# Neighbourhood attention of a two-block model: value panels first, and the q and k projection panels inside the loop over groups

**Trace summary.** The page is one execution under the profiler, slowest core; times in us unless marked ns, Lnnn a source line. Parts: engine busy times, 40 slices in busy tenths (PEclk is TensorE's granted clock), DMA queues, the critical chain, the costliest instruction groups (busy, mean ns, idle before and its releaser), DMA issues.

```text
span 3107.7 us, 48774 instructions
## 1 busy us (share of the span) xinstructions
PE 3051.3 (98%) x17714; PEld 2594.2 (83%) x17714; DVE 1880.8 (61%) x3622; ACT 1272.3 (41%) x2142; POOL 204.7 (7%) x350
## 2 busy tenths in 40 slices
PE   9999999999999999999999999999999999999999
PEld 7677899975779998888888888888888888786999
DVE  5555656654567576555676556755557555656554
ACT  4546565343665643222332452322223222336443
POOL 0000000000000010000010000011110111023000
PEclk9999999999999999999999999999999999999999
DMA  5222356622225573444453114445554555462454
GB/s 181 83 76 81 124 174 196 215 95 75 82 89 173 185 238 129 145 148 143 136 190 109 55 62 138 130 150 151 155 161 135 155 158 156 152 178 62 150 182 156
DMA packets 122711, 431.18 MB, mean 139 GB/s; under 512 B 16176, under 2 KB 19504, under 8 KB 122048
## 3 DMA queue, kind: packets, MB, share of 16 engines
q1 hardware_dynamic: 93776, 336.28, 33.0%
q0 software_dynamic: 26880, 86.47, 10.1%
q10 hardware_dynamic: 1904, 6.36, 0.5%
HBM read 427.99 MB, written 8.85 MB: 141 GB/s over the span
## 4 chain that ended last, share of the span: by engine, by line
PE 66%; DVE 1%; ACT 1%; DMA 1%; issue 0%; DVEq 0%; SPq 0%; ACTq 0%
PE ps L429 18%; PE ps L430 18%; PE ps L431 18%; PE ps L510 1%; PE ps L512 1%; PE ps L511 1%; PE ps L922 1%; PE ps L460 1%; PE ps L465 1%; PE ps L461 1%; PE ps L898 1%; PE ps L525 1%; DMA raw<-in_panels 1%; PE ps L981 0%; PE ps L924 0%; PE ps L960 0%
## 5 line engine op out<-in xcount | busy, mean ns | idle before, releaser
L1005 ACT ACTIVATE whi<-raw 128x1024 fp32r<-128x1024 f32 x632 | 668.5, 1058 | 1367.6 <-PE ps L431 854.0
L1576 DVE TENSOR_TENSOR wlo<-raw,whi 128x1024 fp32r<-128x1024 f32 x632 | 773.2, 1224 | 704.3 <-ACT whi L1005 669.7
L429 PE MATMUL ps<-xhi,whi 128*128 128x512 f32 (+2 forms) x2792 | 942.8, 338 | 7.4 <-DVE wlo L1576 7.0
L431 PE MATMUL ps<-xhi,wlo 128*128 128x512 f32 (+2 forms) x2792 | 930.8, 333 | 0.0
L430 PE MATMUL ps<-xlo,whi 128*128 128x512 f32 (+2 forms) x2792 | 930.0, 333 | 0.0
L429 PEld LDWEIGHTS ps<-xhi,whi 128*128 128x128 f32 x2792 | 527.8, 189 | 75.5 <-issue 17.6
L430 PEld LDWEIGHTS ps<-xlo,whi 128*128 128x128 f32 x2792 | 527.8, 189 | 51.2 <-issue 1.0
L431 PEld LDWEIGHTS ps<-xhi,wlo 128*128 128x128 f32 x2792 | 527.9, 189 | 49.6
L387 POOL DMA_DIRECT2D modraw<-in_mod x288 | 155.0, 538 | 2598.1 <-DVE modsum L1683 2414.8
L429 PE MATMUL ps<-ghi,whi 128*128 128x512 f32 (+1 forms) x704 | 255.2, 362 | 0.0
L430 PE MATMUL ps<-glo,whi 128*128 128x512 f32 (+1 forms) x704 | 255.2, 362 | 0.0
(11 more groups left out here) (361 smaller groups left out, 4307.7 us busy)
## 6 DMA issues: line engine op xcount, KB each, us to landing
raw<-in_panels SPq DMA_DIRECT2D x632, 512.0 KB, 3.4
modraw<-in_mod POOLq DMA_DIRECT2D x288, 256.0 KB, 3.0
bias_by_column<-in_rpb POOLq DMA_DIRECT2D x16, 476.2 KB, 8.8
bia<-bias_by_column POOLq DMA_DIRECT2D x32, 96.0 KB, 2.7
rtab<-in_rtab ACTq DMA_DIRECT2D x2, 1312.0 KB, 6.9
wuq<-in_wuq ACTq DMA_DIRECT2D x2, 768.0 KB, 6.5
con<-in_con SPq DMA_DIRECT2D x1, 1345.5 KB, 11.6
h<-in_x SPq DMA_DIRECT2D x1, 1088.0 KB, 6.5
```

The costliest lines, as they stand in the source:

```text
L429: pe.matmul(out, w_hi, x_hi, start=start, stop=False)
L431: return pe.matmul(out, w_lo, x_hi, start=False, stop=stop)
L1005: act.activation(whi[:, s * PW:(s + 1) * PW], raw[:, s * PW:(s + 1) * PW], ACT.Copy).then_inc(hi_split, 1)
L1576: dve.tensor_tensor(wlo[:, s * PW:(s + 1) * PW], raw[:, s * PW:(s + 1) * PW], whi[:, s * PW:(s + 1) * PW].bitcast(F32), ALU.subtract).then ...
```

**Timings so far.**

- median of 3 runs: 3112.96 us (3109.67 to 3113.27)
- span of the profiled execution, first to last instruction: 3107.7 us
- median less that span: 5.3 us
- PE busy: 3051.3 us, 98%
- DVE busy: 1880.8 us, 61%
- ACT busy: 1272.3 us, 41%
- POOL busy: 204.7 us, 7%
- HBM traffic: 141 GB/s over the span

**Task.**

```python
qc, kc, vc = project(xc)          # 256 context tokens
ql, kl, vl = project(xl)          # 256 tokens on a 4 x 64 grid; xl, xc are normed
# 16 heads of 64; q is scaled by 64 ** -0.5
# each query sees a window of 4 x 16 grid places, with a learned bias, and all context tokens
p = softmax(concat([s_nb + bias, s_cx]))
o = p_nb @ v_window + p_cx @ vc
yl = o @ w_o
```

**Patch.** The order of panels becomes: eight value panels, then q and k panels in turn (q0, k0, q1, k1, ...). The first value panels are now the ones that follow the norm chunk by chunk (`token_quarter(..., fresh=True)`, four banks), and no `first_tiles` is used here.

Four projections are made ahead of the loop; the other twelve stand in groups 0 to 11. In group g PE now does: transposes g, scores g + 2, projection g + 4, values g - 1. Scores wait for the copies of the q and k that they need (new semaphore `n_qk`) and use banks 4 and 5, except groups 1 and 15 (6 and 7); projections use banks 0 to 3, then 6 and 7. ACT in group g: copy of projection g + 3, exp g + 1, wait for values g - 1, copies of transposes g, perhaps a `nat_hi`, a split. DVE: probabilities g + 1, biased scores g + 2, perhaps a `nat_low`, a split that does not wait for `panel_done` (`ahead_of_use`). The table for exp is loaded ahead of the loop.

The sixteen modulation halves among the q and k panels are gone; the retention's output projection has two a panel instead of one. The diff, cut to its core:

```diff
+N_PROJ, N_EARLY = 2 * NC, 4
+        def projection_bank(i):
+            return i if i < N_EARLY else 6 + i % 2
+        def score_bank(g):
+            return 6 if g in (1, NH - 1) else 4
...
-            def token_quarter(banks, q, tok, w):
+            def token_quarter(banks, q, tok, w, fresh=False):
                 wh, wl = panel()
                 for kk in range(2):
                     k = 2 * q + kk
+                    if fresh:
+                        lane.take(nhi_ready)
+                        for b, (c0, n) in zip(banks, tok):
+                            xh = xhi[:, k * w + c0:k * w + c0 + n]
+                            pe.matmul(bank(b, 0, 512, 0, n), xh, wh(4 * kk, 512), start=(k == 0), stop=False)
+                            pe.matmul(bank(b, 0, 512, 0, n), xh, wl(4 * kk, 512), start=False, stop=False)
+                        lane.take(nlo_ready)
+                        for b, (c0, n) in zip(banks, tok):
+                            last = pe.matmul(bank(b, 0, 512, 0, n), xlo[:, k * w + c0:k * w + c0 + n], wh(4 * kk, 512), start=False, stop=(k == NC - 1))
+                        continue
...
-                tiles(8, xhi, xlo, NX, T2, first=FIRST)
-                tiles(8, xhi, xlo, T2, T2)
                 tok = [(i * P, P) for i in range(4)]
+                banks = [new_bank() for _ in tok]
+                for q in range(4):
+                    token_quarter(banks, q, tok, T2, fresh=True)
                 for q in range(4):
                     token_quarter((4, 5, 6, 7), q, tok, T2)
                 wait_tiles(lane)
+                def nat_projection(i):
+                    b, T = projection_bank(i), (NX, T2)[i % 2]
+                    if i == N_EARLY:
+                        pe.wait_ge(n_mx, 4)
+                    if i >= N_EARLY + 2:
+                        pe.wait_ge(n_qk, i - 1)
+                    wh, wl = panel()
+                    for k in range(NC):
+                        last = three(bank(b, 0, T), wh(k), wl(k), xhi[:, k * T2:k * T2 + T], xlo[:, k * T2:k * T2 + T], k == 0, k == NC - 1)
+                    last.then_inc(panel_done, 1)
                 def nat_scores(g):
                     c, tt = divmod(g, 2)
+                    pe.wait_ge(n_qk, 2 * c + 2)
+                    if 2 < g < NH - 1:
+                        pe.wait_ge(n_mx, 2 * g)
+                    elif g == 2:
+                        pe.wait_ge(n_mx, 2)
...
+                for i in range(3):
+                    nat_projection(i)
+                lane.take(wide_free, 4)
+                nat_scores(0)
+                nat_projection(3)
+                nat_scores(1)
                 for g in range(NH):
                     for j in range(2):
                         pe.wait_ge(n_p, 2 * g + j + 1)
                         if g:
                             pe.wait_ge(n_pt, 2 * g - 1 + j)
+                        elif j == 0:
+                            pe.wait_ge(n_qk, N_EARLY)
                         ...
                         last.then_inc(n_t, 1)
+                    if g + 2 < NH:
+                        nat_scores(g + 2)
+                    if g + N_EARLY < N_PROJ:
+                        nat_projection(g + N_EARLY)
                     if g:
                         nat_values(g - 1)
-                    if g + 3 < NH:
-                        pe.wait_ge(n_mx, 2 * g + 4)
-                        nat_scores(g + 3)
...
# ACT
+                def projected(i):
+                    lane.panel.add()
+                    act.wait_ge(panel_done, lane.panel.value())
+                    b, c = projection_bank(i), i // 2
+                    if i % 2:
+                        act.activation(kn[:, c * T2:(c + 1) * T2], bank(b), ACT.Copy).then_inc(n_qk, 1)
+                    else:
+                        act.activation(qn[:, c * NX:(c + 1) * NX], bank(b, 0, NX), ACT.Copy, scale=64 ** -0.5).then_inc(n_qk, 1)
...
+                for i in range(3):
+                    projected(i)
+                    split()
                 nat_exp(0)
+                projected(3)
+                split()
                 for g in range(NH):
+                    if 0 < g <= N_PROJ - N_EARLY:
+                        projected(g + N_EARLY - 1)
                     if g + 1 < NH:
                         nat_exp(g + 1)
                     if g:
                         act.wait_ge(n_o, g)
                     for j in range(2):
                         act.wait_ge(n_t, 2 * g + j + 1)
                         act.activation(npt[:, j * 512:(j + 1) * 512], bank(N_TR + j), ACT.Copy).then_inc(n_pt, 1)
                     if g % 2 == 0 and g:
                         nat_hi(g // 2 - 1)
+                    if g + N_EARLY < N_PROJ:
+                        split()
...
# DVE
-                        if mod and mod(m, e):
+                        for _ in range(int(mod(m, e)) if mod else 0):
                             mod_half()
...
-                residual(16, T2, add2(0, 1), mod=lambda m, e: True)
+                residual(16, T2, add2(0, 1), mod=lambda m, e: 2)
...
-                for i in range(16):
-                    next_panel()
-                    lane.tile.add()
-                    mod_half()
...
+                def ahead_of_use():
+                    lane.panel.add()
+                    split()
+                for i in range(3):
+                    ahead_of_use()
+                nat_biased(0)
+                ahead_of_use()
+                nat_probs(0)
+                nat_biased(1)
+                for g in range(NH):
+                    if g + 1 < NH:
+                        nat_probs(g + 1)
                     if g + 2 < NH:
                         nat_biased(g + 2)
                     if g % 2 and g > 1:
                         nat_low(g // 2 - 1)
+                    if g + N_EARLY < N_PROJ:
+                        ahead_of_use()
...
# panels
-    out += [feature_tiles(w[:, 0:1024]), feature_tiles(w[:, 1024:2048]), value_tiles(w[:, 2048:3072]), feature_tiles(a["nat_w_o_2"][0])]
+    qk = np.stack([feature_tiles(w[:, 0:1024]), feature_tiles(w[:, 1024:2048])], 1).reshape(-1, P, PW)
+    out += [value_tiles(w[:, 2048:3072]), qk, feature_tiles(a["nat_w_o_2"][0])]
```

More of the change, by code:

```diff
@@ L313, in build_program @@
             sem("retention_" + n) for n in ("decay_exp", "rope", "decay_exponents", "decays", "scores", "decayed_scores", "out", "values_centred", "squares_added", "squares", "square_sums", "roots", "normed"))
-        n_s, n_mx, n_e, n_p, n_t, n_pt, n_o, n_hi, n_lo = (
-            sem("neighbour_" + n) for n in ("scores", "biased_and_row_maxima", "exps", "probs", "transposed", "transposed_copied", "out", "out_hi", "out_lo"))
+        n_qk, n_s, n_mx, n_e, n_p, n_t, n_pt, n_o, n_hi, n_lo = (
+            sem("neighbour_" + n) for n in ("projections_copied", "scores", "biased_and_row_maxima", "exps", "probs", "transposed", "transposed_copied", "out", "out_hi", "out_lo"))
         wide_free, bias_win = sem("wide_tiles_evacuated"), sem("bias_windowed")
@@ L944, in block2 @@
                 wait_tiles(lane)
+                def nat_projection(i):
[8 more added lines that the diff above has]
+                    last.then_inc(panel_done, 1)
                 def nat_scores(g):
                     c, tt = divmod(g, 2)
+                    pe.wait_ge(n_qk, 2 * c + 2)
[3 more added lines that the diff above has]
+                        pe.wait_ge(n_mx, 2)
                     for j in range(2):
                         p0 = 64 * j
[L950 removed]
+                        pe.matmul(bank(score_bank(g) + j), qn[p0:p0 + 64, c * NX + tt * P:c * NX + (tt + 1) * P], kn[p0:p0 + 64, c * T2:(c + 1) * T2], start=True, stop=True).then_inc(n_s, 1)
                 def nat_values(g):
@@ L1521, in evacuate, with evacuate_wide @@
                         if tt % 2 == 0:
-                            act.activation(vn[:, tt * D + 512:(tt + 1) * D], bank(b), ACT.Copy).then_inc(bank_free[b], 1)
+                            act.activation(vn[:, tt * D:tt * D + 512], bank(b), ACT.Copy).then_inc(bank_free[b], 1)
                         lane.tile.add()
+                def evacuate_wide():
+                    for tt in (0, 2):
+                        act.activation(vn[:, tt * D + 512:(tt + 1) * D], bank(4 + tt), ACT.Copy).then_inc(wide_free, 1)
+                for before in (evacuate, evacuate_wide):
+                    for _ in range(3):
+                        next_panel()
+                    next_panel(before)
+                act.preload_act_table(ACT.Exp)
+                def projected(i):
[6 more added lines that the diff above has]
+                        act.activation(qn[:, c * NX:(c + 1) * NX], bank(b, 0, NX), ACT.Copy, scale=64 ** -0.5).then_inc(n_qk, 1)
                 def nat_exp(g):
@@ L2322, in evacuate, with evacuate_wide @@
                         if tt % 2:
-                            copy(vn[:, tt * D + 512:(tt + 1) * D], b, None, 0, P, 512)
```

(10 more changed lines are left out.)

21 lines of the change are left out of this document (removed).

**After the run.** The edit hardly moved the run time (+0.43%).

The changed kernel takes 3125.51 us (median of 4 runs, 3124.45 to 3132.80), the kernel before on the same chip 3113.11 (4 runs, 3109.67 to 3116.12): a ratio of 1.0043, 95% interval 1.0027 to 1.0058, so 8 to 18 us slower. The forecast was 3122.2 us, slower.

A forecast was written before the change was run, and what follows sets the result against it. TensorE, busy 98% of the span, bounds the kernel. New attention-stage stalls of 22.4 against 16.5 (+5.9) plus the retention's +3.3 give +9.2 on 3107.7, 3116.9; 5.3 around the span makes 3122.2 us, range 3111 to 3128.

The forecast's parts named there:

- Value panels chased: Attention stage's start: value panels following the norm keep PE from waiting on it; 7.3 us won at no cost.
- Handover: Loop groups 2 to 15: next transposes wait after the values through the single `npt` buffer; 14 x 0.86 = 12.0 us.
- chains of the last groups: DVE and ACT work (biased scores, exp, probabilities) in the last groups has some 4 us each and should fit.
- Wait on projections: Loop, six groups: scores wait for a k copy behind `npt` copies and split on ACT; 6 x 0.91 = 5.5 us.
- Start of the loop: PE idles ahead of the first transposes while split and probabilities finish; 2.5 us, between 1.4 and 3.6.
- Entering a panel: Loop: first matmul after the values takes 0.22 instead of 0.12 us; 12 entries, 1.2 us, from 0 to 3.
- Moved halves in this stage: Attention stage: DVE loses 16 modulation halves and loads shift queues; costed at nothing.
- End: End of the attention loop: the last values still wait 1.19 us for both copies.
- Retention's tail: Retention's output projection: two modulation halves at the last panel delay the last residual update; +3.3 us, 1.2 to 5.
- second rival: Clock falls in the loop, one dip per pair of groups: +9 more, 3131 us; chance 0.12.
- The first: Rival: retention's tail hidden (+1.2) and projections' copies timely (0 instead of 5.5): +1.6, 3114.6 us; chance 0.18.
- The third: Rival: the panel hides all 14 handovers and six projection waits in the loop: -8.3, 3104.7 us; chance 0.12.

The follow-up runs named there:

- second experiment: Changed kernel with one swap in TensorE's loop, values of the group before ahead of the panel: ratio 1.0000 to the kernel before, stage 168.84 us.
- halves spread: Changed kernel with 23 modulation halves in the retention's output projection, none at its last panel, 9 in the feed-forwards: ratio 1.0025 to the kernel before.
- 22 fillers: Changed kernel with 22 more filler matmuls on TensorE in the retention's tail: ratio 1.0044 to the kernel before, tail 12.25 us.

**Why the prediction came out as it did.**

- *Value panels chased:* right. The eight take 43.6 us (2707.31 to 2750.93), pure work, and the 7.3 us are won.
- *Handover:* right in place and size, 14 waits of 0.79, 0.86 as a delay, 12.0 us; two buffers take 13 of them away. The chains of the last groups, which "should fit", fit behind these waits alone: with two buffers group 15 still waits 0.73 for its probabilities. The Trainium skill (Perfetto Trace Analysis, Optimization Strategy) says that the same gap repeating on the engine that should be busy can mean too few buffers; these rows agree.
- *Wait on projections:* right, six, 0.79 as a delay instead of 0.91: 4.7 instead of 5.5. The prediction put the copy behind the `npt` copies in ScalarE's queue, but did not say that both waits go with the one buffer; it added them as two terms.
- *Start of the loop:* the wait was 2.43, forecast 2.5. Not in the sum was the clock behind it: 0.50 in the window above, the scores 2.01 us apart from what follows instead of 1.06, some 1.4 us in all.
- *Entering a panel:* right for the entry, 0.1 each, but half of the cost was not in the sum. A k panel in the loop takes 5.66 to 5.68 instead of 5.46, a q panel 3.06 instead of 2.88: 0.2 x 12 = 2.4 instead of 1.2. The other 0.09 each lie at the panel's end ahead of the values, and are gone where transposes follow (second experiment); why was not tried.
- *Moved halves in this stage:* nothing, as forecast; no wait on a split panel stands in the list.
- *End:* 1.18, as forecast. Sum of the new stalls 2.4 + 1.4 + 12.0 + 4.7 + 2.4 + 1.2 = 24.1 instead of 22.4 (0.4 is not placed); the stage 184.84 instead of 182.7.
- *Retention's tail:* the mechanism right, the size the main miss, +6.53 instead of +3.3 and over the bound of 5. The update came 6.8 us behind the first sums (1962.98 to 1969.81); forecast were 5.0 (they start at 1961.16 in before, and 1966.2). The last half of the panel before ended 1.0 after them (1964.01), where I had it 0.4 ahead (1960.8 against 1961.16), and a slot's next use came 4.25 us after its release (1964.01 to 1968.26) where I took 3.87 from the earlier trace rows: 1.4 + 0.4 = 1.8. The remaining 1.45 is the clock; the second rival named this gap but priced dips in the loop alone.
- *Rivals:* the first fell (the k copy is late in six groups, and the tail is not hidden). The second was half right: the clock does fall, but at the two long pauses, 2.43 and 6.17 us, for some 2.9 us in all, and not once behind the 20 short ones of 0.7 to 0.8 (granted clock 1.00 from 2777 to 2893). The Trainium skill's swing between both levels (TensorE: Matmul & The Clock Gate, A second HAM failure mode) does not set in here. The third needs the other order or the second buffer, as two runs show.

By stages the change costs 6.53 + 8.05 - 0.40 = 14.2 us where +9.2 was forecast; the medians differ by 12.4, within whose interval both lie. So the direction and the mechanism of each term held. But for the 0.8 of the wait on projections, the sizes that missed (tail, clock, leaving a panel) were all too small.

**What to carry to other kernels.**

When work is interleaved to fill waits, look at where the filler stands relative to a single buffer's two users: a 5.5 us panel ahead of the reader hides nothing; between reader and next writer it hides the handover in every group that has a panel (11 of 14), and a second buffer takes away 13 of the 14. A wait that delays a queue's head delays all that stands behind it, so count it once with all its victims (the k copies here) rather than as terms of their own. Side work that is moved into a stage should leave out that stage's last step: two halves a panel cost 6.5 us with two behind the last panel and nothing without these.

**What the runs showed of the hardware.**

- The same pause of 2.43 us ahead of the first transposes was followed by a clock at half in six of eight profiles and by none in two (halves spread, 22 fillers); without the pause none of two has it. With the handovers the same, such a stage took 184.74 to 184.96 us with the dip and 183.26 and 183.27 without, so it varies by 1.6 us from run to run.
- A filled pause keeps the clock: with fillers through 5.80 us it was granted in full in the tail where an idle 6.17 us lost it. All six profiles with an idle pause of 5.6 to 6.6 us there have the clock at half behind it.
